# Two transformer layers on Trainium2: compressed, selected and window attention as one pipeline of 24 heads, with gating and output products woven into its steps

## The chip, the cores and the metric

The kernel runs on one core of one Trainium2 chip, as one launch. The metric is the device time of that launch in microseconds. Below, PE is TensorE (the matrix engine), DVE is VectorE, ACT is ScalarE, SP is SyncE, which issues the loads of the weights.

## The reference, cut to what matters

The program is a first block (differential attention, a dense feed-forward, a recurrent mixer, a mixture of experts) and then a second block of two layers over the same 256 rows of 1024 numbers. Only the second block's layers and the end of the feed-forward are touched here. One layer, in the reference's words:

```python
a = rms_norm_2(h, pre_mix_g[i]);  z = a @ w_in[i]
zq, zkc, zvc, zks, zvs, zkw, zvw, zg, zu, zv = split(z)
kc = compress(zkc, ...);  vc = compress(zvc, ...)      # 15 blocks of 32 rows, two small products with a gelu between
gates = sigmoid(zg)
attn = nsa_attention(q, kc, vc, k_sel, v_sel, k_win, v_win, gates)   # per head: gate0*o_cmp + gate1*o_sel + gate2*o_win
mlp = spatial_gating(zu, zv, ...)      # gelu(u) * (ws @ layer_norm(gelu(v)) + b)
mix = concat([rms_norm_2(attn, attn_out_g[i]), rms_norm_2(mlp, mlp_out_g[i])]) @ w_o[i]
h = h + rms_norm_2(mix, post_mix_g[i])
f = conv_ffn(rms_norm_2(h, pre_ffn_g[i]), ...)
h = h + rms_norm_2(f, post_ffn_g[i])
h = h + sigmoid(rms_norm_2(h, ple_norm_g[i]) @ w_ple_gate[i]) * (p[i] @ w_ple_proj[i])
```

There are 8 heads of 64 numbers, so 24 rounds of attention a layer: 8 over the 15 compressed blocks, 8 over the selected keys, 8 over the window (with 256 rows both of the latter see all earlier keys).

## The kernel before, in words

All big products are made to nearly float32 accuracy out of three products of a shorter format (`product`, L146 to L149). For that each 1 MB piece of weights (128 partitions of 2048 numbers) goes through a ring of four buffers (`Weights`, L72): SP loads it (L110), ACT rounds it to a high part (L121), DVE subtracts for a low part (L131), and PE uses both. Three pieces can be split ahead of use. SP's queue is in the order of the pieces in `plan` (L335 to L341), and each load waits until the piece four earlier has been split, or, for pieces used as they are, used. PE, ACT, DVE and SP each run their own instructions strictly in the program's order and wait for one another on semaphores; there is no planner, the order is written out by hand.

A layer (`second_layer`, L1665) runs through these stages, one after the other:

1. `norm_columns` (L406): the rows' norm; normalised columns in a high and a low part, and in full float32 for the gates.
2. The input projection (`in_tensor` L1701, `in_scalar` L1766, `in_vector` L1823): nine pieces, each 48 matmuls of 256 columns. Pieces 0 to 4 are queries, keys, values and the inputs of the compression; 5 and 6 are u, 7 and 8 are v of the gating. After piece 6, PE turns queries and keys (L1717) and the compression's inputs (L1724); then pieces 7 and 8, the branch gates (L1731), the compression's first product (L1745: 64 matmuls of two passes, the weights stationary, 30 columns moving), the gating's product (L1752), the compression's second product (L1760). ACT applies gelu as it copies the banks (L1770, L1802) and a sigmoid to the gates (L1794).
3. `attend` (L554), first for the 8 compressed heads, then for the other 16. In each step PE makes the scores of head s (L575), turns the weights of head s-1 (L585) and multiplies those of head s-2 by the values (L597). DVE adds the mask (L1882), finds two row maxima (L618) and takes the reciprocal of the sums (L646); ACT takes the exponential (L657); the turned weights are copied by ACT for even heads (L671) and by DVE for odd ones (L669). Scores have four banks, turned weights two, values two. DVE adds each head's result to its place (L1890, L1892).
4. `mix_columns` (L1914): the norms of both halves of the rows (L1925 to L1931), the turn of all 8 column blocks and their parts.
5. `projections` (L491) with four pieces of the output product, 256 columns each, copied out by ACT.
6. `add_normed` (L1947): norm of these rows, times a gain (L1961), added to the residual (L1962).
7. `norm_columns` and `feed_forward` (L917) with a convolution: 22 tiles, results in four banks, copied out by DVE (L1028), and `add_normed` again.
8. A gated per-layer input (L1983 to L2007).

The dense feed-forward of the first block uses the same `feed_forward`; there DVE adds the four banks to the residual in two instructions (L1026).

## Time and profile before

| | us |
|---|---|
| median of 3 runs | 2787.06 |
| lowest, highest | 2784.93, 2787.09 |
| profiled execution | 2787.28 |
| its span | 2786.0 |

| engine | busy us | share of the span | instructions |
|---|---|---|---|
| PE, matmul | 2441.4 | 88% | 13844 |
| PE, weight load | 2150.6 | 77% | 13845 |
| DVE | 1847.4 | 66% | 2250 |
| ACT | 1337.0 | 48% | 1481 |

The profile is of one execution of its own; the span runs from the first instruction of the program to the last. The granted clock of PE is the share of its full 2.4 GHz; it stands at one of two levels, 1.0 (2.4 GHz) or 0.5 (1.2 GHz), and a stretch shows the mean, 0.88 over the whole span. Matmuls overlap, so the start of one to the start of the next is the price of one in a row of them. Idle time of an engine counts only where others wait for it.

### The profile page before, as it was taken

To read this page: it belongs to the slowest core of one execution; us is meant where nothing else is said; L and a number is where in the kernel's file an instruction comes from. 1 tells how busy PE (TensorE), PEld (TensorE's weight loads), DVE (VectorE), ACT (ScalarE), POOL (GpSimd) and SP (SyncE) were. 2 spreads that over 40 slices of the span, in tenths; PEclk is the share of its full clock that TensorE was granted. 3 is DMA by queue.
4 is the path that set the end of the run, shared out by engine and by line. 5 is a ranking of instruction groups with operands and counts; after the bars stand their busy time and mean duration, and the time that the engine had idled before them with its cause. 6 is when DMAs were issued, how large, how long until landed. Compare 5 with 4: busy or idle time off the path is not lost. (4 is left out here: it accounts for less than half of the span.)

```text
span 2786.0 us, 34055 instructions
## 1 busy us (share of the span) xinstructions
PE 2441.4 (88%) x13844; PEld 2150.6 (77%) x13845; DVE 1847.4 (66%) x2250; ACT 1337.0 (48%) x1481; POOL 0.2 (0%) x5
## 2 busy tenths in 40 slices
PE   3958999857999999999999997888699779877996
PEld 3948998857787887878787875886599679667995
DVE  3454554564788989888888886535498643447883
ACT  3443334423676767667677765413333233233332
POOL 0000000000000000000000000000000000000000
PEclk8957999977999999999999999855799887569998
DMA  4402554402699989899989996410345333013550
GB/s 180 142 31 91 189 188 140 148 0 74 259 337 355 352 328 364 339 346 346 352 350 350 354 353 256 159 61 1 117 169 191 124 134 121 16 61 135 190 186 31
DMA packets 78729, 551.72 MB, mean 198 GB/s; under 512 B 9804, under 2 KB 10602, under 8 KB 12394
## 3 DMA queue, kind: packets, MB, share of 16 engines
q1 hardware_dynamic: 74160, 540.05, 52.0%
q10 hardware_dynamic: 4410, 9.45, 1.0%
q8 instruction: 112, 1.84, 0.3%
q14 instruction: 47, 0.39, 0.0%
HBM read 548.42 MB, written 1.05 MB: 197 GB/s over the span
## 5 line engine op out<-in xcount | busy, mean ns | idle before, releaser
L131 DVE TENSOR_TENSOR weights_low<-weight_ring,weights_high 128x2048 fp32r<-128x2048 f32 x504 | 1152.4, 2290 | 387.4 <-ACT weights_high L121 377.7
L121 ACT CAST weights_high<-weight_ring 128x2048 fp32r<-128x2048 f32 x504 | 959.9, 1907 | 171.3 <-PE banks L149 130.4
L147 PE MATMUL banks<-weights_high,hidden_columns_high 128*128 128x512 f32 (+1 forms) x1744 | 614.1, 352 | 54.9 <-DVE hidden_columns_low L372 35.0
L149 PE MATMUL banks<-weights_high,hidden_columns_low 128*128 128x512 f32 (+1 forms) x1744 | 596.4, 342 | 0.0
L148 PE MATMUL banks<-weights_low,hidden_columns_high 128*128 128x512 f32 (+1 forms) x1744 | 596.1, 342 | 0.0
L147 PEld LDWEIGHTS banks<-weights_high,hidden_columns_high 128*128 128x128 f32 x1744 | 337.6, 194 | 94.8 <-issue 51.2
L147 PE MATMUL banks<-hidden_columns_high,weights_high 128*128 128x256 f32 x1312 | 376.3, 287 | 30.0 <-DVE hidden_columns_low L839 20.6
L148 PE MATMUL banks<-hidden_columns_low,weights_high 128*128 128x256 f32 x1312 | 375.7, 286 | 0.0
L149 PE MATMUL banks<-hidden_columns_high,weights_low 128*128 128x256 f32 x1312 | 375.6, 286 | 0.0
L149 PEld LDWEIGHTS banks<-weights_high,hidden_columns_low 128*128 128x128 f32 x1744 | 337.2, 193 | 35.8
L148 PEld LDWEIGHTS banks<-weights_low,hidden_columns_high 128*128 128x128 f32 x1744 | 338.1, 194 | 34.4 <-issue 3.3
L147 PE MATMUL banks<-weights_high,gated_columns_high 128*128 128x512 f32 x712 | 279.4, 392 | 7.2 <-DVE gated_columns_low L1448 7.2
L147 PEld LDWEIGHTS banks<-hidden_columns_high,weights_high 128*128 128x128 f32 x1312 | 256.4, 195 | 32.3 <-DVE hidden_columns_low L839 21.0
L148 PE MATMUL banks<-weights_low,gated_columns_high 128*128 128x512 f32 x712 | 278.1, 391 | 0.0
L149 PE MATMUL banks<-weights_high,gated_columns_low 128*128 128x512 f32 x712 | 277.8, 390 | 0.0
L148 PEld LDWEIGHTS banks<-hidden_columns_low,weights_high 128*128 128x128 f32 x1312 | 256.5, 195 | 1.0
L149 PEld LDWEIGHTS banks<-hidden_columns_high,weights_low 128*128 128x128 f32 x1312 | 256.4, 195 | 0.0
L147 PEld LDWEIGHTS banks<-weights_high,gated_columns_high 128*128 128x128 f32 x712 | 134.1, 188 | 39.7 <-issue 7.1
L149 PEld LDWEIGHTS banks<-weights_high,gated_columns_low 128*128 128x128 f32 x712 | 134.1, 188 | 28.3
L148 PEld LDWEIGHTS banks<-weights_low,gated_columns_high 128*128 128x128 f32 x712 | 134.2, 188 | 26.1
L423 PE MATMUL banks<-gated_columns,residual 128*128 128x128 f32 x320 | 60.9, 378 | 79.3 <-DVE gated_columns L453 79.3
L423 PEld LDWEIGHTS banks<-gated_columns,residual 128*128 128x128 f32 x320 | 59.3, 290 | 83.1 <-issue 75.4
(313 smaller groups left out, 2104.6 us busy)
## 6 DMA issues: line engine op xcount, KB each, us to landing
weight_ring<-in_moe_ff SPq DMA_DIRECT2D x336, 1024.0 KB, 5.6
weight_ring<-in_conv_ff SPq DMA_DIRECT2D x66, 1024.0 KB, 4.8
weight_ring<-in_dense_ff SPq DMA_DIRECT2D x33, 1024.0 KB, 4.8
weight_ring<-in_w_in SPq DMA_DIRECT2D x18, 1024.0 KB, 4.9
weight_ring<-in_b_w_in SPq DMA_DIRECT2D x13, 1024.0 KB, 4.8
weight_ring<-in_a_w_in SPq DMA_DIRECT2D x10, 1024.0 KB, 4.9
weight_ring<-in_cmp_w SPq DMA_DIRECT2D x8, 1024.0 KB, 4.8
weight_ring<-in_w_o SPq DMA_DIRECT2D x8, 1024.0 KB, 4.8
```

The source lines that it names most:

```text
L121: act.copy(self.high[:, s % PARTS, :], self.raw[:, c % RAWS, :]).then_inc(self.high_made.sem, self.high_made.one())
L131: vec.tensor_tensor(self.low[:, s % PARTS, :], self.raw[:, c % RAWS, :], f32(self.high[:, s % PARTS, :]), ALU.subtract).then_inc(self.low_ ...
L147: pe.matmul(to, lh, rh, start=first, stop=False)
L148: pe.matmul(to, lh, rl, start=False, stop=False)
L149: return pe.matmul(to, ll, rh, start=False, stop=last)
L423: last = pe.matmul(turned_bank(i)[:, k, t * P:(t + 1) * P], X[:, t, c * P:(c + 1) * P], DIAG[:, t, :], start=True, stop=True)
```

## The change

**Input projection.** The plan's order becomes pieces 0 to 4, then the four compression pieces, then the pieces of v (7, 8) and of u (5, 6), then the output's. Only pieces 0 to 4 are multiplied ahead of attention; queries and keys and the compression's inputs are turned after piece 4.

**Attention.** The two calls of `attend` become one hand-written pipeline of 24 heads: 8 selected, 8 window, 8 compressed. Scores have two banks, turned weights and values share two. Mask and maximum become one DVE instruction for each half of the queries, which gives the negated scores and their minimum; ACT takes the exponential with scale -1; ACT copies the turned weights of every head; the reciprocal of the sums is taken when the head is finished.

**Woven in.** The steps of PE carry, behind the turn and ahead of the values: the gates (step 0), one compression piece each (steps 1 to 4, now 30 stationary columns and 256 moving, 8 matmuls of two passes a step), half a gating piece each (steps 5 to 8 and 10 to 13), turns and small products (10, 12, 14), the gating's product (15, 8 matmuls of 128 columns for 16 of 64), the turn of the mlp half of the rows by a diagonal of inverse roots (19), and a quarter of the mlp half of the output product each (21 to 24). ACT and DVE carry the splits of the pieces, bank copies, gelus, norms. Gates are made by exp, add and reciprocal for a sigmoid. Gelu is applied after copying, for two pieces at once.

**Output product.** Its weights are laid out as four pieces of 4 row blocks by 512 columns (`half_pieces`). The mlp half is accumulated first (woven in), the attention half after the last head: 12 matmuls of 512 columns for each piece and half of the rows.

**Ends.** `add_normed` reads the four banks as they are finished; squares (ACT) and gain (DVE) are made per 512 columns, and one DVE instruction per half of the rows scales and adds to the residual. `feed_forward` no longer copies its banks out; the dense one adds each bank as it is finished. One more small DMA per layer is issued by ACT (the bias of the compression, 30 x 512).

The core of the diff:

```diff
-        in_w[layer] = W.plan([of_layer("w_in", layer, c, 9) for c in range(9)])
+        in_w[layer] = W.plan([of_layer("w_in", layer, c, 9) for c in range(5)])
         cmp_w[layer] = W.plan([of_layer("cmp_w1", layer, c, 4) for c in range(4)], split=False)
+        rest_w[layer] = W.plan([of_layer("w_in", layer, c, 9) for c in (7, 8, 5, 6)])
...
+        def branches_tensor():
+            banks_free()
+            earlier(pe, copied, roped, evac, finish_v)
+            for s in range(HEADS3 + 2):
+                if s < HEADS3:
+                    scores_tensor(s)
+                if 1 <= s <= HEADS3:
+                    turn_p_tensor(s - 1)
+                if s == 0:
+                    gates_tensor()
+                if 1 <= s < 5:
+                    compress_tensor(s - 1)
+                if 5 <= s < 9:
+                    gating_tensor((s - 5) // 2, (s - 5) % 2)
+                if s == 10:
+                    hidden_turn_tensor()
+                if s == 12:
+                    compressed_out_tensor()
+                if 10 <= s < 14:
+                    gating_tensor((s - 6) // 2, s % 2)
+                if s == 14:
+                    compressed_turn_tensor()
+                if s == 15:
+                    mix_tensor()
+                if s == 19:
+                    half_turn_tensor(1, 4, 2)
+                if s == 21:
+                    pe.wait_ge(hid_low.sem, hid_low.at(2))
+                    pe.wait_ge(gated.sem, gated.at(2))
+                if 21 <= s < 25:
+                    out_tensor((s - 21) // 2, (s - 21) % 2)
+                if s >= 2:
+                    values_tensor(s - 2)
+            half_turn_tensor(0, 0, 4)
+            pe.wait_ge(hid_low.sem, hid_low.at(4))
+            for n in range(2, 4):
+                for t in range(TT):
+                    out_tensor(n, t)
...
+        def turn_p_tensor(h):
+            if compressed(h):
+                pe.wait_ge(p_made.sem, p_made.at(h - 2 * NH2 + 1))
+            else:
+                pe.wait_ge(exped.sem, exped.at(h + 1))
+            if h >= 2:
+                pe.wait_ge(finish_v.sem, finish_v.at(h - 1))
...
+        def branches_scalar():
+            earlier(act, step, roped, columns_in)
+            for s in range(HEADS3 + 2):
+                if s < HEADS3:
+                    weights_scalar(s)
+                if 1 <= s <= HEADS3:
+                    copy_p_scalar(s - 1)
+                if s == 1:
+                    gates_scalar()
+                if s in (3, 5, 8, 10):
+                    W.scalar_high(rest + (3, 5, 8, 10).index(s))
+                if s in (7, 12):
+                    gating_copy_scalar(0 if s == 7 else 2)
+                if s == 9:
+                    gating_copy_scalar(1)
+                    hidden_scalar()
+                    gelu_scalar(0)
+                if s == 11:
+                    hidden_copy_scalar()
+                    root_scalar(1, variance)
+                if s == 14:
+                    gating_copy_scalar(3)
+                    gelu_scalar(1)
+                if s in (14, 16, 18):
+                    W.scalar_high(out_w[layer] + s // 2 - 7)
+                if s == 18:
+                    root_scalar(2, ssq)
+                if s == 20:
+                    half_high_scalar(1, 4)
+                if s == 24:
+                    W.scalar_high(out_w[layer] + 3)
+            act.wait_ge(finish_v.sem, finish_v.at(HEADS3))
+            act.activation(SPARE[:, 0:512], MX[:, 0, 0:512], ACT.Square, accum_out=ssq_a[:, 0:1]).then_inc(squared.sem, squared.one())
+            root_scalar(3, ssq_a)
+            half_high_scalar(0, 0)
...
+        def branches_vector():
+            earlier(vec, layer_in, columns_in)
+            for s in range(HEADS3 + 2):
+                if s < HEADS3:
+                    weights_vector(s)
...
+                if s in (3, 5, 8, 10):
+                    W.vector_low(rest + (3, 5, 8, 10).index(s))
...
+                if s in (12, 13):
+                    gating_rows_vector(s - 12)
...
+                if s in (14, 16, 18):
+                    W.vector_low(out_w[layer] + s // 2 - 7)
+                if s in (16, 17):
+                    gating_vector(s - 16)
+                if s == 18:
+                    half_rows_vector(2, ssq)
+                if s == 20:
+                    half_low_vector(1, 4)
+                if s == 24:
+                    W.vector_low(out_w[layer] + 3)
+                if s >= 2:
+                    finish_vector(s - 2)
+                if s < HEADS3 and compressed(s):
+                    keep_vector(s)
...
+            for i, (q, w, c) in enumerate(segments(h)):
+                last = vec.tensor_tensor_reduce(ps[h % 2][:, c:c + w], bank(h % 2)[:, c:c + w], mask[:, c:c + w], -1.0, 3e38,
+                                                ALU.add, ALU.min, tops[h][:, i:i + 1])
...
+                    last = vec.tensor_tensor(MX[:, t, cut], rows_of(t, h), FING[:, cut], ALU.mult)
...
+                    vec.scalar_tensor_tensor(X[:, t, :], MX[:, t, :], total[:, t:t + 1], X[:, t, :], ALU.mult, ALU.add).then_inc(
+                        x_done.sem, x_done.one())
```

The vector steps that are left out of the cut: the compression's blocks at step 0, the gates at 1, the hidden bias at 6, the statistics of the gating's norm at 10, the compressed keys at 13 and 15.

## Rows read from the trace of the kernel before

**Rows 1.** Busy time by stretch, layer 0 (us; PE, PEld, DVE, ACT, POOL, granted clock, DMA)

```profile
1820.00:1857.20 37.20, 33.60 (x169) 33.11 (x168) 7.65 (x19) 2.96 (x7) 0.00 (x0) 0.51 0.30 114
1857.20:1942.70 85.50, 77.55 (x288) 60.70 (x288) 46.68 (x195) 26.46 (x109) 0.00 (x0) 0.50 0.00 1
1942.70:1964.40 21.70, 3.65 (x16) 3.28 (x16) 10.49 (x14) 13.44 (x21) 0.00 (x0) 0.50 0.26 97
1964.40:1989.00 24.60, 24.55 (x192) 24.44 (x192) 9.17 (x4) 8.17 (x7) 0.00 (x0) 0.94 0.36 129
1989.00:1998.80 9.80, 0.07 (x1) 0.00 (x0) 5.90 (x7) 4.13 (x7) 0.00 (x0) 0.62 0.31 107
2199.00:2211.10 12.10, 0.59 (x3) 0.16 (x1) 8.26 (x9) 3.54 (x6) 0.00 (x0) 0.67 0.00 0
```

**Rows 2.** Chain that ended last, one of layer 0's 16 heads (start, us, what)

```profile
1898.08 1.17 PE banks L597 x6
1899.25 1.58 PE banks L575 x4
1900.83 0.83 PE banks L585 x3
```

**Rows 3.** Timeline of PE, layer 0, small products (start, us, what)

```profile
1815.35 3.65 PE L1731 MATMUL banks<-layer_columns,hidden_columns 128*128 128x24 f32 x32
1818.85 25.77 PE L1745 MATMUL banks<-arena,weight_ring 128*128 128x30 f32 x128
1844.43 7.07 PE L1752 MATMUL banks<-arena 128*128 128x64 f32 x32
1851.43 1.89 PE L1760 MATMUL banks<-layer_columns,arena 128*15 128x64 f32 x16
```

**Rows 4.** Timeline of PE, first piece of the input projection

```profile
1760.45 0.41 PE L149 MATMUL banks<-weights_high,hidden_columns_low 128*128 128x256 f32 x1
1760.66 0.41 PE L147 MATMUL banks<-weights_high,hidden_columns_high 128*128 128x256 f32 x1
```

**Rows 5.** Instruction groups of DVE and ACT in 1883.3 to 1942.7 (busy, mean ns, idle)

```profile
L657 ACT ACTIVATE normalised_rows<-normalised_rows,statistics 128x128 f32<-128x128 f32 (+1 forms) x32 | 14.3, 447 | 41.7 <-DVE statistics L618 41.7
L618 DVE TENSOR_REDUCE statistics<-normalised_rows 128x1 f32<-128x128 f32 (+1 forms) x32 | 9.8, 347 | 0.6
L1882 DVE TENSOR_TENSOR normalised_rows<-banks,causal 128x384 f32<-128x384 f32 x16 | 8.9, 557 | 7.0 <-PE banks L575 6.2
L1892 DVE SCALAR_TENSOR_TENSOR arena<-banks,statistics,arena 128x64 f32<-128x64 f32 x30 | 7.1, 279 | 0.5
L671 ACT COPY normalised_rows<-banks 128x384 f32<-128x384 f32 x8 | 3.6, 455 | 0.0
```

**Rows 6.** The costliest groups of the whole span: splitting weights

```profile
L131 DVE TENSOR_TENSOR weights_low<-weight_ring,weights_high 128x2048 fp32r<-128x2048 f32 x504 | 1152.4, 2290 | 387.4 <-ACT weights_high L121 377.7
L121 ACT CAST weights_high<-weight_ring 128x2048 fp32r<-128x2048 f32 x504 | 959.9, 1907 | 171.3 <-PE banks L149 130.4
```

**Rows 7.** Timeline of ACT: fifth bank copied, a square, a table of functions loaded

```profile
1790.20 0.60 ACT L549 ACTIVATE arena<-banks 128x512 f32<-128x512 f32 x1 [3.38 <-PE banks L149]
...
1945.10 0.61 ACT L1925 ACTIVATE normalised_rows<-arena 128x512 f32<-128x512 f32 x1
...
1945.82 1.28 ACT L1928 ACT_TABLE_LOAD   x1
```

**Rows 8.** Busy time by stretch, inside the first block's recurrent mixer

```profile
580.00:590.00 10.00, 7.18 (x40) 6.80 (x39) 7.04 (x10) 2.89 (x2) 0.00 (x0) 0.74 0.01 2
```

**Rows 9.** Timeline of DVE, end of the dense feed-forward

```profile
448.43 1.22 DVE L1026 TENSOR_TENSOR residual<-residual,banks 128x1024 f32<-128x1024 f32 x1 [1.15 <-PE banks L149]
```

**Rows 10.** Timeline of ACT's DMA queue, start of layer 0

```profile
1743.56 0.45 ACTq L1694 DMA_DIRECT2D row_gain<-in_post_mix_g  x1
```

**Rows 11.** Timeline, layer 1: first product of PE, norm after the residual on DVE

```profile
2280.01 0.55 PE L147 MATMUL banks<-weights_high,hidden_columns_high 128*128 128x256 f32 x1 [4.54 <-DVE hidden_columns L463]
...
2523.03 1.22 DVE L447 CUSTOM_DVE_ANT_0 normalised_rows<-residual 128x1024 f32<-128x1024 f32 x1
```

More of the change, by code:

```diff
@@ L1699, in second_layer, with turn_rows @@
         begin()
+        rest = rest_w[layer]
+        def turn_rows(src, at, to, n, w):
+            for c in range(w):
+                last = pe.transpose(bank(n)[:, c * P:(c + 1) * P], src[:, at, (to + c) * P:(to + c + 1) * P], IDENT[:, :])
+            last.then_inc(turned.sem, turned.one())
         def in_tensor():
@@ L1805, in rope @@
+            for t in range(TT):
+                act.wait_ge(turned.sem, turned.at(5 + t))
+                act.copy(ZT[:, :, t * P:(t + 1) * P], bank(t).rearrange("p (c t) -> p c t", c=4)).then_inc(copied.sem, copied.one())
         def rope(z, cs, heads):
@@ new lines, in turned_bank, with half_turn_tensor @@
+        def turned_bank(b):
+            return bank(b).rearrange("p (k t) -> p k t", k=2)
+        def half_turn_tensor(half_, first_bank, count):
+            pe.wait_ge(rows_v.sem, rows_v.at(count))
+            for i in range(2):
+                for k in range(2):
+                    c = half_ * 4 + 2 * i + k
+                    for t in range(TT):
+                        last = pe.matmul(turned_bank(first_bank + i)[:, k, t * P:(t + 1) * P], MX[:, t, c * P:(c + 1) * P],
+                                         DIAG[:, t, :], start=True, stop=True)
+                last.then_inc(down.sem, down.one())
@@ L1967, in second_layer @@
-        mix_columns()
-        projections(out_w[layer], ["rows"] * 4, [copy_rows(XN, c) for c in range(4)])
-        add_normed()
+        add_normed(made[2:], lambda t, h: bank(4 + 2 * t + h))
         begin()
```

539 lines of the change are left out of this document (339 added, 200 removed).

## The prediction

> **What bounds the kernel now.** I read the busy time by stretch first. In layer 0, fifth piece to the next norm takes 208.6 us (1790.2 to 1998.8 [rows 1, 7]), and PE sets nearly all of it, at two speeds. In the dense stretches its granted clock is 0.94; in the small products and in attention it is 0.50 to 0.51, so 1.2 GHz, though PE is busy 77.55 of 85.50 us there [rows 1]. The chain of waits says the same: a head is 1.58 us of scores, 0.83 of turns, 1.17 of values, 3.58 in all, each released by the one before, with no other engine between [rows 2]. DVE and ACT wait most of the time (ACT 41.7 us for maxima [rows 5]). PE stands still for 3.6 us beside the small products, 8 in attention, 18 in the norm ahead of the output product and 9.7 in the norm behind it (stretch less PE's busy time [rows 1]). So the change can win by filling those waits and by getting the clock up in attention; it loses where ACT or DVE, which get more to do for each step, become the end of a step.
>
> **Prices.** A product of 256 columns follows the last after 0.21 us at 1.2 GHz [rows 4] and about 0.12 at 2.4 (24.55 us for 192, with some 3 us of them at the lower clock [rows 1]). Half a gating piece, 24 of them, is 5.1 or 2.9 us; a quarter of the mlp output product, 12 of twice the width, 5.1 or about 2.7. A windowed head is 3.6 us [rows 2] or, halved, 1.8 at 2.4 GHz (an estimate: no row shows attention at that clock). A float32 pass of up to 128 columns is 0.22 at 1.2 GHz (7.07/32) and 0.11 at 2.4 (3.65/32) [rows 3]. A pass of 256 columns, as the compression now has, has no row on this path: at least 0.22, if the weight load sets it, at most 0.57, (1.58 − 2 × 0.22)/2, which is what a pass of 256 leaves of the scores [rows 2]. I take twice the narrow one, 0.43; the ends stay for the range. The one DVE instruction for mask and maximum costs per head at least 0.56 (one reading of the scores) and at most 0.56 + 2 × 0.35 (today's three) [rows 5]; I take 0.7, near the lower end, as each score is read once. The pair of exponentials is 1.0 with its reads, a copy 0.46, finishing a head 0.9 (two of 0.28 and two small ones) [rows 5]; a split 1.9 on ACT, then 2.3 on DVE [rows 6]; a table 1.28 [rows 7].
>
> **The sum, layer 0.** Up to the fifth piece nothing changes, but for one more DMA issue on ACT ahead of the norm, 0.4 [rows 10]. The weights' loads follow the new plan; the gating pieces wait for the compression's buffers, released in steps 1 to 4 and needed two steps later, so I cost SP at nothing; if a load were late, the split on ACT would wait, and the exponential behind it.
>
> *To the first scores*, 4.6: the bank's copy 0.6 [rows 7] and eight more ACT copies, each about half a microsecond (0.46 for the nearest [rows 5]), which were hidden under pieces 5 to 8 and now lie open.
>
> *Steps 0 to 4*, 47.4: PE idles in those copies and then makes the thin gates (3.65 at 2.4 GHz; after such products the clock fell in the trace, 0.51 from 1820 [rows 1, 3]), so I take 1.2 GHz. Step 0 is 1.6 + 5.4 (gates, partly at the lower clock) = 7.0. A compression step is 16 × 0.43 = 6.8; steps 1 to 4 are 9.1 and 3 × 10.4. Against 25.77 for today's first product [rows 3] that is a gain of nothing: 27 us of the same passes, wider.
>
> *Steps 5 to 15*, 74.6: eight gating halves. A run of products at 1.2 GHz took the clock up in the stretch from 1964.4 [rows 1], so I take 2.4 after the first: 8 × (2.9 + 1.8) = 37.6, 2.7 for the slow start, 9 for steps 9, 14, 15 without a gating half, 9.5 for turns, the second small product, the gating's product (16 passes) and a clock lost once: 58.8 on PE. The rest are waits. ACT and DVE make the split of a piece in one and the same step, and DVE finishes head s−2 behind it, for which PE's turn in the next step waits. After a step with a split this comes late: scores, 0.7, 1.0, 0.46, 1.9, 2.3, 0.9 is 7.3 after the scores, where PE needs 4 to 5: waits of 1.0, 3.0 and 3.7 behind steps 5, 8 and 10, and 1.3 for the gelu ahead of the turn in step 10. Step 14 adds a bank copy, a table, a gelu of 1.06 and the split: 11.0, where PE is there after 3.7: 7.3. Together 16.
>
> *Steps 16 to 25*, 57.5: the compressed heads need half to two thirds of a head's PE time (with a turn of 3.4 in step 19 and four quarters of the output product, three at 2.4 GHz, 38.6 on PE up to the last finished head), but DVE has two splits, two gating products of 2.1 and the masks' second pass there, ACT two splits and a table. PE waits 6.6 in step 17, 1.4 in 18, 5.4 in 19, 3.0 in 21 (the parts of the mlp columns), 2.4 after: 18.9.
>
> *The attention half*, 21.3: norm 3.4 (square, table, root, diagonal), turn and parts 5.8, where it was 21.7 in all; then 4 × 2.7 with 1.3 at the lower clock, 12.1. *The end*, 5.3: last square 0.8, gain 0.7, small ones 1.3, two residual instructions of 1.23; it was 9.8 [rows 1].
>
> 4.6 + 47.4 + 74.6 + 57.5 + 21.3 + 5.3 = 210.7 against 208.6, and 0.4: 2.5 lost. The feed-forward's end falls from 12.1 [rows 1] to about 5.6, as the banks are read while the last are made: 6.5 won. Layer 0 wins 4.0. Layer 1 takes 243.0 from first product to norm [rows 11], 4 more than layer 0 for a clock that fell earlier; I take the new stretch alike in both, so 8.0. The dense feed-forward adds by banks: of 2 × 1.2 [rows 9] it keeps 0.7, so 1.7. In all 13.7.
>
> The profiled execution is 2787.28, 0.22 above the median: 2787.3 − 13.7 = 2773.6, for the median **2773**.
>
> The exponential, gelu and root now alternate: ten table loads a layer where there were six. At 1.28 each [rows 7] three lie on the path of the sum (steps 9, 14, the last root). The Trainium skill (ScalarE: Activation LUTs, section Table sets: the hidden batching unit) says to batch calls by table set, and speaks against this change; at its 2.7 us a load the sum would be about 8 higher, an estimate from that page. The row has less than half of that, and I go by the row.
>
> **The rivals.** *A, the compression lifts the clock.* Its new passes stream 256 columns back to back, as the dense stretches do, and those lifted the clock. Against it: only 30 of the array's columns work, and attention, with half the rows in its scores, stayed at 0.50 however busy [rows 1]. If it rises, three steps fall from 10.4 to 5.2, step 1 by 1.7 and step 5 by 2.7, less 2.5 of a wait for a split that was covered: 17 a layer, **2739**. The lower end of the pass's price gives about the same; its upper end 64 × 0.14 = 9 a layer more, 2791.
>
> *B, slower: woven products stay at 1.2 GHz.* In the recurrent mixer PE, busy 7.18 of 10 us in bursts with waits on DVE between them, had a mean clock of 0.74 [rows 8]: it fell and rose over and over. Steps with products and waits of 3 to 7 us between could do the same. Ten halves and quarters at 2.2 to 2.4 more, and six heads between them at 1.8 more, are 34 a layer, 67 in all: **2840**. It decides where more than one in five of the woven steps (13.7/67) is slower than in my sum. For the sum speaks that three of four such steps have no long wait. The Trainium skill (TensorE: Matmul & The Clock Gate, section HAM oscillation — how this bites in real kernels) describes this: short bursts with waits between them drop back each time. By that rule it would be 2840.
>
> *C, no change.* Each step hands over between engines about six times and my walk allows 0.1 for each; with 0.15 more a step and engine on the path, twice in 24 steps, that is 7 a layer, **2787**. Nothing excludes it: today's heads show no hand-over at all, PE being the bound.
>
> That the change does not do what it says, weaving so that nothing is covered, is half in the sum already: 35 us of new waits a layer against the 39 that it removes.
>
> **How the numbers follow.** Sum as worked out 0.42, A 0.33, B 0.12, C 0.13. The likeliest is the sum, 2773, its own range 2760 to 2790. The range 2732 to 2808 takes in A with a little below it, both ends of the pass, and a part of B; beyond lie most of B and a bit of A, some 0.2. A measurement of this kernel tells about 0.2%, 5.6 us, from no change. Faster by more: three quarters of the sum's cases, all but none of A's, a little of C's: 0.65. Within: 0.07 of the sum, 0.07 of C: 0.14. Slower: the rest, 0.21.
>
> **What would show it.** After: heads 0 to 4 some 10 us apart with a clock of 0.5 (A: near 1.0 and 5 apart); 4.7 between the turns of steps 6, 7, 12 and 13; PE idle some 7 us ahead of the turns in steps 15 and 17 and 5 in 19, ended by DVE's finishing instruction or its reduction of the kept weights; the clock at 1.0 in the gating halves (B: 0.5 to 0.75); from the last head to the output product 9 us; from the last matmul to the residual 5. It is wrong if PE waits little in steps 14 to 21, if splits are late for their loads, or if the one DVE instruction costs more than today's three.

## The result, and the profile after

The changed kernel takes **2740.35 us** (median; 2737.0 to 2743.17) where the kernel before takes 2785.99 beside it: a ratio of **0.9833**, 95% interval 0.9818 to 0.9848. It is 45.6 us faster, where 13.7 had been forecast. The direction and the range were right and the size was not. The time is the one worked out for rival A (2739).

The first lines of the page of the changed kernel, its span and the busiest engine:

```profile
span 2740.3 us, 33493 instructions
...
PE 2383.2 (87%) x13532; PEld 2076.1 (76%) x13533; DVE 1815.6 (66%) x2310; ACT 1344.4 (49%) x1507; POOL 0.2 (0%) x5
```

From the first product of a layer to the next norm, layer 0 took 238.95 us before (1759.88 to 1998.83) and takes 224.47 now (1758.15 to 1982.62). Layer 1 took 243.02 and takes 220.66. From the feed-forward's last product to the next product of PE 11.8 us have become 5.07 and 5.02 in the two layers. The stages of layer 0 in the changed kernel, cut where the prediction cut them: steps 1 to 4, 5 to 15, 16 to 25, the attention half's norm and turn, its products, the end. The last columns are the granted clock, the DMA share and GB/s:

```profile
core 0: us, PE busy (x) PEld busy (x) DVE busy (x) ACT busy (x) POOL busy (x), PEclk, DMA share, GB/s
1802.80:1828.81 26.01, 24.81 (x112) 14.38 (x111) 6.71 (x27) 7.29 (x22) 0.00 (x0) 0.89 0.35 122
1828.81:1901.77 72.96, 58.38 (x374) 52.51 (x373) 31.01 (x108) 34.66 (x74) 0.00 (x0) 0.79 0.23 87
1901.77:1956.20 54.43, 34.90 (x160) 28.22 (x159) 26.73 (x117) 17.61 (x51) 0.00 (x0) 0.71 0.12 42
1956.20:1964.96 8.76, 3.79 (x17) 3.49 (x17) 3.36 (x11) 3.89 (x8) 0.00 (x0) 0.50 0.25 105
1964.96:1977.20 12.24, 12.24 (x46) 10.01 (x47) 2.08 (x3) 2.06 (x6) 0.00 (x0) 0.84 0.00 0
1977.20:1982.62 5.42, 0.72 (x4) 0.26 (x2) 3.57 (x6) 0.89 (x3) 0.00 (x0) 0.99 0.00 0
```

Read the first line against [rows 1]. A stretch full of attention and small products has a mean clock of 0.89 where the old ones had 0.50 to 0.51, and its four steps take 26.0 us where the sum had 40.3. The other lines lie close to the sum: 73.0 for 74.6, 54.4 for 57.5, 8.8 for 9.2, 12.2 for 12.1, 5.4 for 5.3. Ahead of them the first five pieces, which the sum left as they were, took 1.3 us more (31.7 for 30.3 from the first product to the fifth copy), the way on to the first scores 4.7 for 4.6, and step 0 (1794.53 to 1802.80) 8.3 for 7.0, its gates at a clock of 0.50 from beginning to end.

The timeline of PE in steps 1 and 2 of layer 0 shows when the clock rose (start, length, line, shapes, number of matmuls):

```profile
1802.80 1.65 PE L1810 MATMUL banks<-arena 64*128 64x128 f32 x4
...
1805.21 5.22 PE L1860 MATMUL banks<-weight_ring,arena 128*30 128x256 f32 x16
1810.36 0.92 PE L1810 MATMUL banks<-arena 64*128 64x128 f32 x4
...
1811.69 3.66 PE L1860 MATMUL banks<-weight_ring,arena 128*30 128x256 f32 x16
1815.29 0.88 PE L1836 MATMUL banks<-arena,normalised_rows 128*128 128x64 f32 x6
1816.10 0.92 PE L1810 MATMUL banks<-arena 64*128 64x128 f32 x4
```

L1810 is a head's scores: 1.65 us in step 1, as in [rows 2], and 0.92 in steps 2 to 9, nearly half, as estimated. L1860 is the compression in its new form: 16 passes in 5.2 us while the clock rises, then in 3.66 us, 0.23 a pass. So attention does run at 2.4 GHz here, which no row of before could show. The granted clock of the same stretch, cut where it rises (the last columns as above):

```profile
1805.20:1808.40 3.20, 3.20 (x9) 1.38 (x9) 0.64 (x2) 1.42 (x6) 0.00 (x0) 0.50 0.00 0
1808.40:1828.80 20.40, 19.20 (x97) 11.57 (x94) 5.43 (x21) 5.84 (x16) 0.00 (x0) 1.00 0.44 155
```

It goes from the lower level to the upper within the first compression step, while PE has no gap, and stays up to the end of the fourth.

What the sum said of the waits can be read off the same timeline. These are turns of heads (L1823) ahead of which PE stood still, in steps 6, 11, 15, 17 and 19, with the idle time and what ended it in brackets:

```profile
1836.67 0.87 PE L1823 MATMUL banks<-identity,normalised_rows 128*128 128x128 f32 x3 [2.13 <-DVE arena L2106]
...
1870.44 0.88 PE L1823 MATMUL banks<-identity,normalised_rows 128*128 128x128 f32 x3 [2.58 <-DVE arena L2109]
...
1897.38 0.88 PE L1823 MATMUL banks<-identity,normalised_rows 128*128 128x128 f32 x3 [7.66 <-DVE arena L2109]
...
1911.25 0.61 PE L1823 MATMUL banks<-identity,normalised_rows 128*15 128x128 f32 x2 [7.00 <-DVE statistics L2093]
...
1922.42 0.61 PE L1823 MATMUL banks<-identity,normalised_rows 128*15 128x128 f32 x2 [4.69 <-DVE statistics L2093]
```

They were forecast as 1.0, 3.7, 7.3, 6.6 and 5.4. Layer 1 has the same five (3.03 for 2.58 in step 11, the others within 0.1). L2106 and L2109 are DVE's finishing instructions, L2093 its reduction of the kept weights, the two releasers that were named. The queue behind the longest of them, on ACT and DVE in step 14:

```profile
1889.99 1.28 ACT L2025 ACT_TABLE_LOAD   x1
1891.28 1.06 ACT L2025 ACTIVATE arena<-arena 128x1024 f32<-128x1024 f32 x1
1892.25 1.88 ACT L121 CAST weights_high<-weight_ring 128x2048 fp32r<-128x2048 f32 x1
1894.15 1.28 ACT L1994 ACT_TABLE_LOAD   x1
1894.16 2.29 DVE L131 TENSOR_TENSOR weights_low<-weight_ring,weights_high 128x2048 fp32r<-128x2048 f32 x1 [6.05 <-ACT weights_high L121]
...
1896.76 0.48 DVE L2109 SCALAR_TENSOR_TENSOR arena<-banks,statistics,arena 128x64 f32<-128x64 f32 x2
```

DVE stood 6.05 us at the head of its own queue for ACT's half of the split. Behind it lay the instructions that finish head 12, for which PE waited. So that wait looks like DVE's order of work and not its speed; the runs on the order of the splits below test it.

### The profile page after: what moved, and what is told of

Its sections match the earlier page's. It is cut to its first block and busy times, and to the rows that moved or that the text cites. A ratio compares the mean times of both kernels' runs of the same rounds, so it can differ in the third digit from the quotient of the medians.

```text
span 2740.3 us, 33493 instructions
## 1 busy us (share of the span) xinstructions
PE 2383.2 (87%) x13532; PEld 2076.1 (76%) x13533; DVE 1815.6 (66%) x2310; ACT 1344.4 (49%) x1507; POOL 0.2 (0%) x5
## 5 line engine op out<-in xcount | busy, mean ns | idle before, releaser
L148 PE MATMUL banks<-weights_low,hidden_columns_high 128*128 128x512 f32 (+1 forms) x1680 | 589.8, 351 | 0.0
L147 PEld LDWEIGHTS banks<-weights_high,hidden_columns_high 128*128 128x128 f32 x1680 | 330.3, 197 | 77.8 <-issue 27.5
L149 PEld LDWEIGHTS banks<-weights_high,hidden_columns_low 128*128 128x128 f32 x1680 | 329.2, 196 | 40.9
L148 PEld LDWEIGHTS banks<-weights_low,hidden_columns_high 128*128 128x128 f32 x1680 | 330.6, 197 | 37.5 <-issue 3.4
L1994 ACT ACTIVATE normalised_rows<-normalised_rows,statistics 128x128 f32<-128x128 f32 (+1 forms) x96 | 38.2, 398 | 176.0 <-DVE statistics L2085 175.9
L986 ACT ACTIVATE silu_columns<-arena 128x256 f32<-128x256 f32 x44 | 18.4, 418 | 211.3 <-DVE arena L1002 211.3
```

The costliest lines, as they stand in the source:

```text
L147: pe.matmul(to, lh, rh, start=first, stop=False)
L148: pe.matmul(to, lh, rl, start=False, stop=False)
L149: return pe.matmul(to, ll, rh, start=False, stop=last)
L986: act.activation(SG[:, j % 2, :], gate, ACT.Silu).then_inc(silued.sem, silued.one())
L1994: last = act.activation(ps[h % 2][:, c:c + w], ps[h % 2][:, c:c + w], ACT.Exp, bias=tops[h][:, i:i + 1], scale=-1.0, accum_out=tots[h][:, ...
```

## The experiments

Two things were to be settled: whether the compression's new form raised the clock by itself (theory) or the weaving did, with PE left without gaps (rival); and whether the waits are the queues that the sum described. The edits are shown shortened: constants stand as numbers, start and stop flags and the changes that follow from an edit elsewhere are left out. The kernel before, timed beside these runs, had medians of 2782.6 to 2783.6, some 3 us under the 2786.0 of the result, so small differences are read from ratios and stretches.

**The old form in the new steps.**

```
-  for j in range(8):
-      matmul(bank(4)[0:30, kv * 256:(kv + 1) * 256], FL[:, kv, :, 8 * part + j], w[:, j, :])
+  for hid in range(2):
+      for j in range(8):
+          matmul(bank(4 + 2 * hid)[:, kv * 30:(kv + 1) * 30], w[:, j, hid * P:(hid + 1) * P], FL[:, kv, :, 8 * part + j])
```

> The changed kernel, with the compression's first product in its old form inside steps 1 to 4: 128 columns of the weights stand, 30 blocks move, 32 narrow passes a step in place of 16 wide ones; the turn of the hidden rows and its copy fall away with it. Theory (the new form itself lifts the clock): granted clock 0.50 through steps 1 to 4, about 10 us each and 40 in all where the changed kernel takes 26.0, and a slow start of step 5; 14 to 17 us a layer, 2768 to 2774 us. Rival (PE without a gap in these steps lifts it, whatever the form): clock near 1.0 from step 2 on, 32 passes of 0.11 us are 3.5 a step as now, 2735 to 2745 us.

Measured: 2761.09 us, ratio 0.9915 (0.9898 to 0.9932) to the kernel before, so slower than the changed kernel by 21 us in the medians and 23 in the ratios; that is below the theory's 2768 to 2774 and far above the rival's 2745. The timeline of PE in its step 2:

```profile
1808.31 1.65 PE L1810 MATMUL banks<-arena 64*128 64x128 f32 x4
1809.89 0.90 PE L1823 MATMUL banks<-identity,normalised_rows 128*128 128x128 f32 x3
1810.58 6.87 PE L1862 MATMUL banks<-arena,weight_ring 128*128 128x30 f32 x32
1817.27 1.52 PE L1836 MATMUL banks<-arena,normalised_rows 128*128 128x64 f32 x6
1818.72 1.65 PE L1810 MATMUL banks<-arena 64*128 64x128 f32 x4
```

The step takes 10.41 us (1808.31 to 1818.72), at 1.2 GHz throughout: the 10.4 of the sum to the second digit, and steps 1 to 4 together its 40.3. PE has no gap in it, so the rival falls. From the first scores to the next norm it takes 201.1 us in layer 0 against 188.1, 13 more, a little under the expected 14 to 17; part of that (0.7) is the turn of the hidden rows, which is gone too.

**Passes of half the length.**

```
-  matmul(bank(4)[0:30, kv * 256:(kv + 1) * 256], FL[...], w[:, j, :])
+  for hid in range(2): matmul(bank(4 + 2 * hid)[0:30, kv * 128:(kv + 1) * 128], FL[...], w[:, j, hid * P:(hid + 1) * P])
```

> The changed kernel, with each pass of 256 weight columns made as two of 128: the same 30 blocks stand, the same work, 32 passes a step. If few standing columns and weights that stream are enough, whatever the pass's length: clock near 1.0 from the second half of step 1 on, 32 passes of about 0.11 us, 2740 us within 6. If it takes the pass of 256: clock 0.50 in steps 1 to 4, 32 passes of 0.22 are 7 us a step, 14 to 17 us a layer more, 2768 to 2774 us. If the clock rises but a pass of 128 costs as much as one of 256 (the standing side's load sets it, 0.22): steps 2 to 4 some 3.5 us longer, 2765 us at a clock near 1.0.

Measured: 2738.71 us, 0.9831 (0.9805 to 0.9856), the time of the changed kernel. The second compression step in its timeline:

```profile
1805.85 0.55 PE L1823 MATMUL banks<-identity,normalised_rows 128*128 128x128 f32 x3
1806.33 3.70 PE L1862 MATMUL banks<-weight_ring,arena 128*30 128x128 f32 x32
1809.96 0.88 PE L1836 MATMUL banks<-arena,normalised_rows 128*128 128x64 f32 x6
```

32 passes of 128 columns take 3.70 us where 16 of 256 take 3.66, at the same clock. Between 128 and 256 moving columns the number and the length of the passes make no difference. The old form differs from both in two ways, 128 columns standing and only 30 moving; no run here separates the few standing columns from the longer stream.

**Without most of the passes.** One of eight is left (`for j in range(7, 8)`).

> The changed kernel, with 7 of every 8 passes of the compression's first product left out, so that the compressed branch computes from an eighth of its sum. Theory (those passes lift the clock): the heads of steps 1 to 4 run at a granted clock of 0.50, 4 us a step and some 16 in all where it is 26.0 now, and the clock rises only in the gating pieces behind step 5, which cost 3 to 5 us more: 5 to 7 us a layer less than 2740, 2726 to 2732 us. Rival (the half-row heads rise by themselves, now that no wait stands between them): clock near 1.0 from step 2 on, steps of 2.5 to 3, 12 to 15 us a layer less, 2710 to 2716 us.

Measured: 2720.67 us in one run. The scores of its step 2 in the timeline:

```profile
1803.66 1.65 PE L1810 MATMUL banks<-arena 64*128 64x128 f32 x4
```

The heads alone stay at 1.2 GHz until the gating products begin, so the heads of steps 1 to 4 owe their 2.4 GHz to the passes between them. The time lies between theory and rival. But from the first scores to the next norm, layer 0 takes 180.6 us and layer 1 177.5, 7.5 and 7.2 less than in the changed kernel, close to the theory's 5 to 7. The rest arose ahead of layer 0, whose first norm began at 1732.7 us here and at 1740.2 there. Nothing was changed in that part, which varies between the profiles here (that norm begins between 1732.7 and 1740.9 in kernels alike up to there), so stretches are compared below and not spans.

**The new form in the kernel before.** Nothing else is changed; turn and bias of the hidden rows are left out.

```
-  for hid in range(2):
-      for j in range(8): matmul(bank(2 * kv + hid)[:, 0:30], w[:, j, hid * P:(hid + 1) * P], FL[...])
+  for j in range(8): matmul(bank(2 * kv)[0:30, 0:256], FL[...], w[:, j, :])
```

> The kernel before, with nothing changed but the form of the compression's first product: 30 blocks stand, 256 weight columns move, 64 recorded passes a layer where there were 128. The result is left as it falls in its bank: turn and bias of the hidden rows are left out, the gelu behind it reads what lies in the banks. Theory (the form lifts the clock): a first stretch of it at 0.50, then 1.0: 64 passes take some 14 to 17 us where the old ones take 25.8, 9 to 12 us a layer, 2762 to 2768 us; the attention behind it falls back to 0.50. Rival (the price at 1.2 GHz as forecast, 0.43 a pass, no lift): 27 us, 2786 us within 6, clock 0.50.

Measured: 2749.79 us, 0.9881 (0.9864 to 0.9897): 33 us faster, more than the theory asked for. Its small products in layer 0 (gates, the compression's first product, the gating's, the compression's second):

```profile
1809.28 3.97 PE L1731 MATMUL banks<-layer_columns,hidden_columns 128*128 128x24 f32 x32
1813.18 15.31 PE L1744 MATMUL banks<-weight_ring,arena 128*30 128x256 f32 x64
1828.41 3.79 PE L1751 MATMUL banks<-arena 128*128 128x64 f32 x32
1832.13 1.07 PE L1759 MATMUL banks<-layer_columns,arena 128*15 128x64 f32 x16
```

In [rows 3] the product took 25.77 us and the two behind it 9.0 (7.07 and 1.89). Here they are 15.3 and 4.86. The clock falls under the thin gates here too: it is 0.53 in the first 2.8 us of the new passes (1813.18 to 1816.00). But these bring it back, and it is 1.00 behind (1816 to 1828, and in the two products that follow). From the gates to the first scores its mean is 0.91, where it was 0.56. That stretch is 14.1 us shorter (42.7 to 28.6), and layer 1's 16.1 (44.7 to 28.6). The expectation counted the first term alone. A small part of the gain is owed to what this kernel leaves out: the turn takes 0.6 us a layer in the changed kernel. Attention behind it is back at a clock of 0.52 (106.5 us from the first scores to the output product; 106.4 before). The whole change gained 45.6; this one part, put into the old order, gains 33 (with the turn left out).

**The ends.** Every entry of `made` waits for the last product: `[(t, h) + made[-1][2:] for t, h, _, _ in made]`.

> The changed kernel, with every square, gain and residual instruction at the ends of the output product, of both feed-forwards of the layers and of the dense one waiting for the last bank's product, not for its own bank's. Theory (the ends' gain is overlap): three squares of about 0.8 and their gains come behind the last product again, 2 to 2.5 us more at each of four ends and about 1.5 at the dense one, 2749 to 2752 us; what remains of the gain of 6.5 and 4.4 us an end is the second pass and the copy that are no longer made. Rival (nothing is covered, the banks come all within the last microsecond): 2740 within 4. Rival (the overlap is all of it): 2760 us or more.

Measured: 2744.04 us, 0.986 (0.9844 to 0.9877). Each of the four ends of the layers takes 1.9 us longer in the profile (output product to norm 4.70 to 6.56, feed-forward to the next product 5.05 to 6.93), 7.6 together, where the two medians differ by 3.7 and the two ratios by 0.27%, 7.5 us. The time is below the 2749 to 2752 of the theory and at the edge of the 2740 within 4 of "nothing is covered", so the stretches decide: the overlap is real and smaller than expected. At the dense feed-forward the way from the last product to the next product of PE grows from 3.85 to 5.08 us. The greater part of an end's gain (4.8 of 6.7 and 3.2 of 5.1 us) stays without the overlap; what else was changed there is the second pass over the rows and the copy, no longer made.

**The order of the splits.** First DVE's half one step behind ACT's.

```
-  if s in (3, 5, 8, 10):        W.vector_low(rest + ...)
+  if s in (4, 6, 9, 11):        W.vector_low(rest + ...)
-  if s in (14, 16, 18):         W.vector_low(out_w[layer] + ...)
+  if s in (15, 17, 19):         W.vector_low(out_w[layer] + ...)
```

> The changed kernel, with DVE's half of seven splits a layer made one step behind ACT's half (steps 4, 6, 9, 11 and 15, 17, 19 in place of 3, 5, 8, 10 and 14, 16, 18). Theory (PE's waits are DVE's finishing instructions queued in order behind a split that itself waits for ACT): the waits of 1.2, 2.1, 2.1 and 2.6 us ahead of the turns in steps 4, 6, 9 and 11 vanish, 7.7 in step 15 falls to about 2, 7.0 in step 17 to about 3 with some of it back in step 18; 12 to 17 us a layer, 2706 to 2716 us. Rival (the exponentials behind ACT's part of the split set these steps, or the clock falls where PE no longer runs at length): the waits stay or move on, 2740 within 6.

Then both halves spread over steps in which their engines have little else.

```
-  scalar_high: 3, 5, 8, 10 and 14, 16, 18, 24    vector_low: the same steps
+  scalar_high: 3, 5, 7, 10 and 12, 13, 16, 23    vector_low: 4, 6, 8, 11 and 14, 15, 22, 24
```

> The changed kernel, with the splits spread over steps in which ACT and DVE have little else: ACT's halves in steps 3, 5, 7, 10 and 12, 13, 16, 23, DVE's in 4, 6, 8, 11 and 14, 15, 22, 24. By the theory of the queues: as with the one step's delay, and besides step 15 loses nearly all of its 7.7 us (no split behind the gelu), steps 17 to 19 keep 3 + 2 + 2 for the gating products and the diagonal, 17 to 21 us a layer in all, 2698 to 2706 us. Rival (these waits only hide others): above 2715 us.

And with two quarters of the output product behind the last head.

```
-  if 21 <= s < 25: out_tensor((s - 21) // 2, (s - 21) % 2)
+  if 21 <= s < 23: out_tensor((s - 21) // 2, (s - 21) % 2)
   ...
+  for t in range(TT): out_tensor(1, t)
   half_turn_tensor(0, 0, 4)
```

> The same spread of the splits, and two quarters of the output product taken out of steps 23 and 24 and made behind the last head, where PE stands still for 5.4 us for the attention half's norm. Theory: those 5 us of products fill that wait and keep the clock up for the other half of the output product, while the compressed heads' steps, short on PE, become bound by DVE and ACT at 2.5 us each: 3 to 5 us a layer better than with the spread alone, 2689 to 2699 us. Rival: without the products the last heads wait for DVE as long as the products took, and nothing is won: within 3 us of the spread alone.

Measured: 2697.98 us, 0.9694 (0.9677 to 0.971); 2675.47, 0.9609 (0.9589 to 0.963); 2666.29, 0.9579 (0.9563 to 0.9595). All three are well below what was expected of them. The waits ahead of the turns of heads in layer 0 shrink from 32.9 us to 19.4 with DVE's half one step later and to 13.6 with both halves spread; those of steps 15 and 17, 7.66 and 7.00, become 4.24 and 4.00 in the first of these runs, where about 2 and 3 were expected. The stretch from the first scores to the next norm says why. It is shown for both layers: first the changed kernel, then the three in turn, each in a fence of its own; the columns are those of the stages above.

```profile
1794.53:1982.62 188.09, 143.10 (x741) 116.45 (x741) 76.99 (x283) 68.67 (x169) 0.00 (x0) 0.76 0.19 68
2289.98:2474.64 184.66, 138.14 (x741) 112.54 (x741) 76.77 (x284) 68.66 (x169) 0.00 (x0) 0.79 0.19 69
```

```profile
1788.56:1952.97 164.41, 132.68 (x741) 107.58 (x741) 76.94 (x283) 68.82 (x169) 0.00 (x0) 0.83 0.22 77
2266.92:2430.86 163.94, 132.33 (x741) 107.40 (x741) 76.72 (x283) 68.79 (x169) 0.00 (x0) 0.83 0.21 78
```

```profile
1790.20:1946.41 156.21, 130.04 (x741) 105.06 (x741) 76.89 (x284) 68.73 (x169) 0.00 (x0) 0.86 0.22 81
2255.08:2411.86 156.78, 132.97 (x741) 107.67 (x741) 76.73 (x283) 68.73 (x169) 0.00 (x0) 0.85 0.22 81
```

```profile
1793.81:1944.71 150.90, 128.23 (x741) 103.45 (x741) 76.89 (x283) 68.65 (x169) 0.00 (x0) 0.87 0.23 84
2253.74:2410.31 156.57, 136.04 (x741) 109.79 (x741) 76.73 (x284) 68.63 (x169) 0.00 (x0) 0.83 0.22 81
```

Take layer 0 in the first two. The stretch is 23.7 us shorter. PE's idle time fell from 45.0 to 31.7 us (stretch less busy time), by 13.3: that is what the theory of the queues asked for. But the same 741 matmuls also took 10.4 us less, at a clock of 0.83 for 0.76. There the waits had been paid nearly twice, once as waits and once in the products behind them, and the expectations had only the first. In layer 1 the second part is smaller: 14.9 us of idle time went (46.5 to 31.6) and 5.8 of matmul time with it. DVE and ACT did the same work throughout (77 and 69 us). Two quarters behind the last head bring 5.3 us in layer 0 and 0.2 in layer 1, where the clock fell once more (0.83 for 0.85).

**The table loads.** The three gelus of a layer are exponentials instead: `ACT.Gelu_apprx_tanh` to `ACT.Exp` in `hidden_scalar` and `gelu_scalar`.

> The changed kernel, with its three gelus a layer computed as exponentials, another function in their place, so that ACT stays on one table in steps 1 to 10 and 12 to 17: 4 of the 10 table loads a layer fall away, two ahead of gelus and two ahead of the exponentials behind them. Theory (the loads cost 1.28 us where they lie on the path): the one in step 14 is inside the wait of 7.7 us, the one in step 9 inside that of 2.1 or ahead of the hidden rows' turn, those ahead of the exponentials stand beside DVE's splits: 1.3 to 2.6 us a layer, 2734 to 2738 us. Rival (all four lie on the path, as calls to other tables would have it): 5 us a layer, 2730 us. Rival (all covered): 2740 within 1.5.

Measured: 2719.76 us, 0.9763 (0.9747 to 0.978): 20 us less than the changed kernel, far more than any of the three expected. The stretch from the first scores to the norm, in both layers:

```profile
1794.79:1975.15 180.36, 138.54 (x741) 112.22 (x741) 76.96 (x283) 63.42 (x165) 0.00 (x0) 0.80 0.19 70
2283.19:2463.26 180.07, 138.24 (x741) 112.03 (x741) 76.74 (x283) 63.42 (x165) 0.00 (x0) 0.80 0.19 71
```

ACT is busy 5.2 us less (four loads of 1.28), PE waits 3.2 and 4.7 us less (in layer 0 the wait of step 11 falls from 2.58 to 0.81 and that of step 15 from 7.66 to 6.37), and in layer 0 its matmuls take 4.6 less. That is 7.7 and 4.6 us, 12.3 in all. Not all of it is the loads': 2.4 of the matmuls' 4.6 lie in the gating half of step 6 (5.5 us, here 3.1), ahead of which the wait is 2.13 in both kernels. The half of step 11, whose wait did shrink, takes 3.1 for 4.2. The two profiled executions differ by 16.1 and the medians by 20.6; what lies beyond the 12.3 is outside these stretches and was not traced to a cause. The kernel computes another function, so it prices the loads and is no faster version of this program.

**The gates turned round too**, in the best of the kernels above.

```
-  matmul(bank(7)[:, t * 24:(t + 1) * 24], HT[:, i, t * P:(t + 1) * P], wg[:, i, :])      for 2 t, 8 i
+  matmul(bank(7)[0:24, 0:256], wg[:, i, :], HT[:, i, :])                                 for 8 i
+  ...
+  two turns of 24 rows, after a copy out of the bank
```

> The kernel with the spread splits and the covered norm, and in it the thin gates of step 0 turned round as the compression was: their 24 columns stand, 256 hidden columns move, 16 recorded passes where there were 32, and two turns and a copy behind them. By the theory of the form (passes that stream 256 columns get the clock up, thin ones let it fall): 16 passes of 0.22 to 0.43 are 3.7 to 6.9 us where the thin ones took 6.05 in the profile, and the first compression step's 5.1 us fall to 3.7 where the clock is up by then: 2 to 4 us a layer better than the same kernel without it, 2658 to 2662 us. Rival (the clock is down from the waits ahead, whatever comes): 16 times 0.43, a turn more, 0 to 1 us a layer worse, 2666 to 2669 us.

Measured: **2659.21 us, 0.9547 (0.9531 to 0.9563)**, the fastest here. Its PE in steps 0 and 1 of layer 0:

```profile
1790.28 4.76 PE L1846 MATMUL banks<-hidden_columns,layer_columns 128*24 128x256 f32 x16
1794.98 0.92 PE L1810 MATMUL banks<-arena 64*128 64x128 f32 x4
...
1796.30 0.30 PE L1852 MATMUL banks<-identity,arena 24*128 24x24 f32 x2
1796.53 3.66 PE L1864 MATMUL banks<-weight_ring,arena 128*30 128x256 f32 x16
```

The gates take 4.76 us where the thin ones take 6.05 in the same kernel without this edit, and the first compression step 3.66 where it takes 5.08: the clock is up before it begins. From the first scores to the norm it is 149.3 and 148.4 us in the two layers, where the kernel without it has 150.9 and 156.6. In the medians the gain is 7.1 us, inside the expected 2 to 4 a layer. But the layers won 1.6 and 8.2: in layer 0 gates and first compression step give 2.7, less the turns and what lies behind; in layer 1 PE's products of the whole stretch take 9.9 less, at a clock of 0.88 for 0.83, and why they do was not traced.

## Why the prediction was wrong in size

**The step that failed is the one headed "Steps 0 to 4".** It said: "A compression step is 16 × 0.43 = 6.8; steps 1 to 4 are 9.1 and 3 × 10.4. Against 25.77 for today's first product [rows 3] that is a gain of nothing". The price at 1.2 GHz was right. Of the first compression step some 3.2 us lie at that clock (1805.2 to 1808.4), which at 0.43 is 7 of its 16 passes, and the other 9 at 0.23 give the rest of its 5.2 us. The clock was wrong: the passes raised it within that step, and steps 2 to 4 ran at 2.4 GHz. 26.0 us stand where 40.3 were forecast, 14 a layer (25.6 in layer 1).

That case was in the prediction as **rival A**, worked out as 17 us a layer and 2739 us, with a chance of 0.33 against the sum's 0.42. What decided between them was the argument that attention stayed at 0.50 however busy it was, and that only 30 columns of the array would work. Both facts are true. The run without the passes shows that the first bears on the heads alone, and the runs with the new form show that the second did not keep the clock down. The rows that should have weighed more are [rows 1] and [rows 3] read together: the clock was up in the dense products and fell under the thin ones, in layer 0 some 2 us into the old compression, whose passes move 30 columns, in layer 1 already under the gates, which move 24. What the change turns round is just that product.

That rival A's time was met to 1 us is in part luck. Its 17 a layer were right in kind and nearly in size: 14.3 in steps 1 to 4, and step 5 at 2.4 GHz. But terms that were off by 1 to 6 us each, named below, cancel in the total.

**Without the lift** the sum can be tested as it stood, with the old form in the new steps: 2761 us measured, 2773 forecast, and steps 1 to 4 at 40.3 in both. From first product to norm that kernel takes 237.6 and 233.6 us, where the sum had some 241.5 in each layer. Of the terms in layer 0, the way to the first scores and step 0 took 2.4 us more than the sum, steps 5 to 15 some 3.1 less (71.5; the turn of the hidden rows and the gelu's wait ahead of it are not in that kernel) and all behind them some 3.0 less.

**Steps 5 to 15** held: 73.0 for 74.6, the waits 2.1, 2.1, 2.6 and 7.7 for 1.0, 3.0, 5.0 (3.7 behind step 10 and 1.3 for the gelu) and 7.3. (The 16 of the sum adds up to 16.3, a matter of rounding.) The one DVE instruction for mask and maximum takes 0.28 and 0.42 us for a head's two halves, the 0.7 that was assumed. **Steps 16 to 25**: 54.4 for 57.5, with the waits where they were named. PE's idle time there is 19.5 us (54.43 less 34.90), forecast 18.9; so PE's own work was overstated by some 4. **The attention half and the end**: 8.8, 12.2 and 5.4 us for 9.2, 12.1 and 5.3.

**The feed-forward's end** won 6.7 us where 6.5 was forecast. **The dense feed-forward's** 1.7 came out as 1.1: from its last product to the next product of PE it is 3.85 us where it was 4.96. DVE's four additions begin directly behind a split, with no wait for a bank, and run in a row, so the split held them back. **The two layers** were taken as alike; layer 1 takes 3.8 us less than layer 0 (220.66 and 224.47), PE's matmuls 5.0 less on a clock of 0.79 for 0.76, 2.4 of them in the half of step 6 (see rival B).

**A cost that the sum lacked** lies behind the norm that ends the stretch. These are the feed-forward's first products in layers 0 and 1, before and, in the second fence, after:

```profile
2011.08 0.36 PE L147 MATMUL banks<-hidden_columns_high,weights_high 128*128 128x256 f32 x1 [1.89 <-DVE hidden_columns_low L459]
...
2534.35 0.35 PE L147 MATMUL banks<-hidden_columns_high,weights_high 128*128 128x256 f32 x1 [1.89 <-DVE hidden_columns_low L459]
```

```profile
1996.73 0.55 PE L147 MATMUL banks<-hidden_columns_high,weights_high 128*128 128x256 f32 x1 [5.13 <-DVE weights_low L131]
...
2490.14 0.55 PE L147 MATMUL banks<-hidden_columns_high,weights_high 128*128 128x256 f32 x1 [5.13 <-DVE weights_low L131]
```

Before, the first pieces of the feed-forward were split under the output product (ACT at 1983.84 in layer 0), and PE waited for its columns alone. Now ACT begins with them behind the norm (1992.37), and PE waits for DVE's half. From the norm to this product it takes 14.1 and 15.5 us where it took 12.3 and 11.3. From the norm to the feed-forward's last product it is 202.4 and 204.4 us where it was 200.8 and 198.3, and 202.3 to 204.6 in every run here with the new layer. So 7.7 us of what the two layers and their ends gained in these profiles (50.4) is lost again; no run put that split back.

**Rival B**, woven products that stay at 1.2 GHz, happened in part. Of the eight gating halves of layer 0, those of steps 6, 10 and 11, each after a wait of 2.1 to 2.6 us (for step 10 it lies in step 9), take 5.5, 5.5 and 4.2 us; the other five take 3.1. A wait did not do this each time. Ahead of step 6 the changed kernel, the one with passes of half the length, the one with late ends and the one without gelus all wait 2.1 us in both layers: behind it the half took 3.1 us in five of these eight layers, layer 1 of the changed kernel among them, and 4.6 to 5.5 in three. What decides that, the runs do not show; by 1.5 to 2.4 us a layer two profiles of one order of work can differ from it alone. Of the four quarters of the output product the first takes 5.0, after its 2.5 us of waiting, and the others 3.0. The sum had one loss of the clock and one slow start in steps 5 to 15, and one slow quarter. In the three kernels with moved splits the waits shrink and the clock rises from 0.76 to 0.87 in layer 0. The Trainium skill (TensorE: Matmul & The Clock Gate, section HAM oscillation — how this bites in real kernels) describes short bursts with waits between them that drop back each time; the runs agree for the four named, each behind a wait, and not for the rest, so 2840 did not come. **Rival C**, hand-overs of 0.15 us more, did not happen: steps 7, 8 and 13, which have no wait, took 4.8 us each with PE never idle, where the sum had 4.7.

**The tables.** The forecast put three loads of 1.28 us a layer on the path, 4 us. The loads measure 1.28 each, as in [rows 7]. With four of the ten gone, the stretch from the first scores to the norm is 7.7 and 4.6 us shorter, in part by the clock. So the Trainium skill (ScalarE: Activation LUTs, section Table sets: the hidden batching unit), with its advice to batch calls by table set, was set aside too lightly: its 2.7 us for one load is twice what these rows show, but what a load costs here is the wait that it lengthens and the products behind it that may then run slower (the half of step 11).

**How the gain is made up.** The form of the compression is 21 to 24 us of the 45.6 in the changed kernel (by the medians 2740 and 2761, or by the gains 45.6 and 21.5), and 33 alone in the kernel before. Without it the change gains 21.5 us (2782.6 to 2761.1), and the four ends of the layers alone win 23.6 (twice 6.7 and twice 5.1, from profiles). In the other order, 33 for the form and 23.6 for the ends are 11 more than the whole change gained. By either subtraction, weaving 24 heads into one pipeline with half of the products gained nothing by itself, and it may have cost up to 11 us (the feed-forward's 7.7 would be part of them): PE waits 32.9 us ahead of the turns of layer 0 (17.1, 10.4 and 5.4 by the three releasers), where the sum had 34.9 of new waits against the 39 that the change removes. The runs with moved splits show that most of these waits need not be there: 13.6 us were left with both halves spread.

## What to carry to other kernels

When a product's operands change places, price it at both clock levels and look at what the engine did in the rows where the clock fell and where it rose; the same arithmetic was 25.8 us in one form and 15.3 in the other, in the same place. When two engines share a task, put the second's half where the first is already done: what stands in order behind a waiting instruction waits as well, whoever needs it. And price a wait of PE with the clock behind it, for what follows may run at the lower level, though not each time: here 13.3 us of idle time took 10.4 us of matmul time with it in one layer, and 14.9 took 5.8 in the other. Last, look for the work that the old order did ahead of its use under a stage that the change shortens: here a split of the next stage's weights came to lie behind the norm.

## What the runs showed that had not been expected

Passes of 128 and of 256 moving columns, over the same 30 standing ones, cost the same for the same work (3.70 and 3.66 us for a step) and left the clock at the same level. The new form brought the clock up from 1.2 GHz and left it up for products behind it that had run at 1.2: 4.86 us where they had taken 9.0. Attention with half the array's rows in its scores ran at 2.4 GHz where such passes or gating products stood between its heads and no long wait had gone before (0.92 us for a head's scores), and at 1.2 GHz without them (1.65). PE without a gap was not enough: with the old form in steps 1 to 4 it was busy for all of 40.3 us at a clock of 0.50. How much of the other products' time each of these lifts is worth beyond the stretches shown was not measured.
